# A hybrid attention layer on eight cores: three key tiles side by side at the start, and compression halves spread one by one

### What does this kernel compute?

```python
h = rms_norm(x, attn_norm_g)                       # x: 512 x 2048, float32
(q_n, kc_n, vc_n, ks_n, vs_n, kw_n, vw_n, g_n,
 q_f, k_f, v_f, f_l, m_a, m_b) = split(h @ w_in)
...
def compress_tokens(kv, pos, w1, w2):              # blocks of 32 tokens, every 16
    blocks = concatenate([ch[:, :-1], ch[:, 1:]], axis=2) + pos
    return gelu(flat(blocks) @ w1) @ w2
...
merged = sigmoid(m_a) * (nsa_attention(...) @ w_branch_nsa) + sigmoid(m_b) * (fox_attention(...) @ w_branch_fox)
x = x + merged @ w_out
u, v = split(rms_norm(x, ffn_norm_g) @ w_up)
x = x + (gelu(causal_dwconv(u)) * v) @ w_down
return rms_norm(x, final_norm_g)
```

### What does the change do?

Three key tiles, where there were two, go side by side through the quarters of `h`; the order of the first eight half tiles follows from it. The first quarter of `x` is loaded in two pieces with a semaphore each. The half tiles of the compression, which stood in the list two together behind each of key tiles 4 to 7, stand one at a time behind key halves, and the last two key halves with any have one ahead of the own halves and one behind. Key tiles 4 and 5 wait for one and two evicted tiles instead of three and four. The matmuls of the norm's row stand behind all four first key tiles instead of behind three and a half.

```diff
-KV_ORDER = [("key", i_) for i_ in range(4)]
-for i_ in range(4):
-    KV_ORDER += [("key", 4 + i_), ("cmp", i_)]
-KV_ORDER += [("val", i_) for i_ in range(N_VAL)]
...
-HALVES = [("key", 0, 0), ("key", 1, 0), ("key", 0, 1), ("key", 1, 1)] + both([("key", 2), ("key", 3)])
...
+SIDE = 3
+HALVES = [("key", i_, h_) for h_ in range(2) for i_ in range(SIDE)] + both([("key", 3)])
+wide_halves_ = both([("key", 4 + i_) for i_ in range(4)] + [("val", i_) for i_ in range(N_VAL)])
+own_halves_, cmp_halves_ = both(("own", j_) for j_ in range(EARLY_OWN)), both(("cmp", i_) for i_ in range(N_C1))
+CMP_BEHIND = {1: 1, 2: 1, 3: 1, 4: 1, 5: 2, 6: 2}
+for n_, half_ in enumerate(wide_halves_):
+    filler_ = own_halves_[n_ * len(own_halves_) // len(wide_halves_):(n_ + 1) * len(own_halves_) // len(wide_halves_)]
     HALVES.append(half_)
...
+    if CMP_BEHIND.get(n_, 0) >= 1:
+        HALVES.append(cmp_halves_.pop(0))
+    HALVES += filler_
+    if CMP_BEHIND.get(n_, 0) == 2:
+        HALVES.append(cmp_halves_.pop(0))
...
-RX_AT = 7
+RX_AT = 8
...
+            if half == 0 and i == 2:
+                pe.wait_ge(c1_ok, 1)
...
-                pe.wait_ge(key_kept, i - 1)
+                pe.wait_ge(key_kept, i - 1 if i >= FRONT + 2 else i - FRONT + 1)
...
-            for i in range(2):
-                n = 2 * (quarter // 2) + i
+            for i in range(SIDE):
+                n = SIDE * (quarter // 2) + i
...
-        run(4, RX_AT)
+        run(2 * SIDE, RX_AT)
...
-        for i in range(4):
+        act.dma_start(x32[:, 0:2, :], all_x[:, 0:2, :]).then_inc(x_in[0], 16)
+        act.dma_start(x32[:, 2:4, :], all_x[:, 2:4, :]).then_inc(x_in0_rest, 16)
+        for i in range(1, 4):
...
         run(0, 1)
         x_high(0)
-        run(1, 2)
+        run(1, 3)
         x_high(1)
         x_high(2)
-        run(2, 3)
+        run(3, 4)
         x_high(3)
-        run(3, 4)
+        run(4, 6)
         own_high()
-        run(4, 5)
         square(TOK)
         square(0)
-        run(5, 6)
+        run(6, 7)
         square(1)
-        run(6, 7)
         square(2)
         square(3)
```

More of the change, by code:

```diff
@@ L68, in both @@
     return [(kind, i, half) for kind, i in chunks for half in range(2)]
-HALVES = [("key", 0, 0), ("key", 1, 0), ("key", 0, 1), ("key", 1, 1)] + both([("key", 2), ("key", 3)])
[L73 to L77, removed]
-    HALVES.append(half_)
-    if half_[0] != "cmp":
-        HALVES += own_halves_[n_ * len(own_halves_) // wide_:(n_ + 1) * len(own_halves_) // wide_]
-        n_ += 1
+SIDE = 3
[5 more added lines that the diff above has]
+    filler_ = own_halves_[n_ * len(own_halves_) // len(wide_halves_):(n_ + 1) * len(own_halves_) // len(wide_halves_)]
+    HALVES.append(half_)
+    if CMP_BEHIND.get(n_, 0) >= 1:
[3 more added lines that the diff above has]
+        HALVES.append(cmp_halves_.pop(0))
+assert not cmp_halves_
 EARLY_END = len(HALVES)
@@ L350, in build @@
     x_in = [sem(f"x_in{i}") for i in range(4)]
+    x_in0_rest = sem("x_in0_rest")
     ring1_in = [sem(f"ring1_in{b}") for b in range(RING1 + MORE1)]
@@ L833, in x_high @@
             for k in range(4 * i, 4 * i + 4):
+                if k == 2:
+                    act.wait_ge(x_in0_rest, 16)
                 A(h_hi[:, k, :], x32[:, k, :], ACT.Copy, scale=cols[:, C_ATTN + k:C_ATTN + k + 1]).then_inc(h_hi_ok, 1)
@@ L1133, in _ @@
         V.tensor_copy(r_sb[:, 512:R_LEN], pb[5][0:HEADS, 0:R_LEN - 512]).then_inc(r_ok, 1)
-        run(5, 7)
+        run(6, 7)
         dve.wait_ge(sqt_ok, TOK + 1)
```

### Where does the old version spend its time?

The page is one execution under the profiler, slowest core; times in us unless marked ns, Lnnn a source line. Parts: engine busy times, 40 slices in busy tenths (PEclk is TensorE's granted clock), DMA queues, the critical chain, the costliest instruction groups (busy, mean ns, idle before and its releaser), DMA issues.

```text
span 1118.3 us, 12194 instructions; the slowest of 8 cores (1085.7 to 1118.3 us)
## 1 busy us (share of the span) xinstructions
PE 1032.3 (92%) x4572; PEld 684.3 (61%) x4572; DVE 713.0 (64%) x971; ACT 605.5 (54%) x763; POOL 15.4 (1%) x32
## 2 busy tenths in 40 slices
PE   4889998999999999989987999899999998999895
PEld 3666777777777788645555565555555554555453
DVE  2561222343333333477877998799989888878886
ACT  3731322343333322366665887787777676667674
POOL 1100000000000000000000000000000000000000
PEclk9977877999999999989998999899999999999998
DMA  8830645444555332599994899999999999999992
GB/s 266 239 130 21 159 140 171 138 147 167 169 160 174 124 99 81 132 323 311 296 293 175 291 327 329 338 340 333 336 338 334 335 343 336 331 341 335 333 356 93
DMA packets 50453, 270.77 MB, mean 242 GB/s; under 512 B 6263, under 2 KB 6519, under 8 KB 28185
## 3 DMA queue, kind: packets, MB, share of 16 engines
q1 hardware_dynamic: 46976, 256.40, 69.5%
q10 hardware_dynamic: 1805, 9.68, 2.8%
q0 software_dynamic: 1616, 3.94, 1.5%
HBM read 269.43 MB, written 0.56 MB: 241 GB/s over the span
## 4 chain that ended last, share of the span: by engine, by line
PE 57%; DMA 30%; DVE 7%; ACT 3%; issue 2%; SPq 0%; ACTq 0%; DVEq 0%; POOLq 0%
DMA ring<-in_w_up_v 18%; PE bank L467 14%; PE bank L468 13%; PE bank L469 13%; DMA ring<-in_w_own 5%; PE bank L536 4%; PE bank L538 4%; PE bank L537 4%; DVE w_lo L1248 3%; DMA bias<-after_dram 3%; DMA x<-in_x_all 3%; PE bank L499 2%; DVE w_lo L1085 1%; DMA ring<-in_w_key 1%; ACT w_hi L953 1%
## 5 line engine op out<-in xcount | busy, mean ns | idle before, releaser
L1248 DVE TENSOR_TENSOR w_lo<-ring,w_hi 128x1024 fp32r<-128x1024 f32 x328 | 384.9, 1220 | 58.1 <-ACT w_hi L953 56.3
L953 ACT ACTIVATE w_hi<-ring 128x1024 fp32r<-128x1024 f32 x328 | 332.8, 1052 | 71.7 <-PE bank L469 31.7
L1085 DVE TENSOR_TENSOR w_lo<-ring,w_hi 128x1024 fp32r<-128x1024 f32 x152 | 185.0, 1221 | 233.6 <-ACT w_hi L844 232.9
L844 ACT ACTIVATE w_hi<-ring 128x1024 fp32r<-128x1024 f32 x152 | 158.2, 1055 | 264.8 <-PE bank L469 94.8
L467 PE MATMUL bank<-w_hi,ho_hi 128*66 128x512 f32 (+1 forms) x608 | 251.6, 414 | 22.7 <-DVE w_lo L1085 17.4
L468 PE MATMUL bank<-w_lo,ho_hi 128*66 128x512 f32 (+1 forms) x608 | 242.5, 399 | 0.0
L469 PE MATMUL bank<-w_hi,ho_lo 128*66 128x512 f32 (+1 forms) x608 | 242.3, 399 | 0.0
L467 PEld LDWEIGHTS bank<-w_hi,ho_hi 128*66 128x66 f32 (+1 forms) x608 | 84.2, 139 | 91.0 <-DVE w_lo L1085 25.5
L467 PE MATMUL bank<-h_hi,w_hi 128*128 128x512 f32 x256 | 108.3, 423 | 29.1 <-DVE h_lo L1080 15.3
L469 PEld LDWEIGHTS bank<-w_hi,ho_lo 128*66 128x66 f32 (+1 forms) x608 | 83.8, 138 | 59.3 <-issue 2.1
L468 PEld LDWEIGHTS bank<-w_lo,ho_hi 128*66 128x66 f32 (+1 forms) x608 | 84.3, 139 | 54.3 <-issue 5.6
(11 more groups left out here) (200 smaller groups left out, 813.1 us busy)
## 6 DMA issues: line engine op xcount, KB each, us to landing
ring<-in_w_own SPq DMA_DIRECT2D x96, 512.0 KB, 6.7
ring<-in_w_up_u SPq DMA_DIRECT2D x44, 1024.0 KB, 30.9
ring<-in_w_up_v SPq DMA_DIRECT2D x44, 1024.0 KB, 32.5
ring<-in_w_down SPq DMA_DIRECT2D x44, 1024.0 KB, 32.8
ring<-in_w_key SPq DMA_DIRECT2D x32, 512.0 KB, 4.9
ring<-in_w_out SPq DMA_DIRECT2D x16, 1024.0 KB, 18.7
ring<-in_w_val SPq DMA_DIRECT2D x24, 512.0 KB, 4.5
ring<-in_w_bra SPq DMA_DIRECT2D x8, 1024.0 KB, 13.4
```

The lines of the kernel that those rows point to most:

```text
L844: A(w_hi[b][:], ring1[slot][:], ACT.Copy).then_inc(kv_hi, 1)
L953: A(w_hi[b][:], ring2[slot][:, HALF * (n % 2):HALF * (n % 2) + HALF], ACT.Copy).then_inc(late_hi, 1)
L1085: V.tensor_tensor(w_lo[b][:], ring1[ring1_slot(n)[0]][:], w_hi[b][:].bitcast(F32), ALU.subtract).then_inc(kv_lo, 1)
L1248: V.tensor_tensor(w_lo[b][:], ring2[slot][:, HALF * (n % 2):HALF * (n % 2) + HALF], w_hi[b][:].bitcast(F32), ALU.subtract).then_inc(late_l ...
```

### How fast was the old version?

| what | before |
|---|---|
| time, median of 3 runs | 1111.24 us (1109.89 to 1118.97) |
| the profiled execution | 1120.31 us, span of its slowest core 1118.3 us |
| spans of the eight cores | 1085.7 to 1118.3 us |
| TensorE matmul | 1032.3 us, 92% of the span |
| VectorE | 713.0 us, 64% |
| ScalarE | 605.5 us, 54% |
| main hardware DMA queue | 256.40 MB, 69.5% of the DMA engines' span |

### Did it help?

Run time went up by 0.84%.

The changed kernel takes 1118.72 us (median of 20 runs, 1115.29 to 1127.76) against 1111.64 us beside it: ratio 1.0084, interval [1.0063, 1.0105]. It is slower by 0.8%, where 1100 us had been predicted.

A forecast was written before the change was run, and what follows sets the result against it. TensorE was taken to bound the first 500 us, transfers from 700 us on. 5 us net at the front, 3.1 us ahead of the values, 1.5 us of gaps and 1.5 us of clock, together 11 of 1111, gave 1100 us (1092 to 1111).

The forecast's parts named there:

- TensorE bounds the first 500 us: Early stage: TensorE is the limit, and time won there moves the whole later transfer stream forward.
- Spreading the compression halves: Stage before the values: a key half between last compression half and values saves 3.1 us, plus 1.5 us of gaps.
- the 3.1 us ahead of the values: TensorE's wait ahead of the first value matmul, 3.1 us, claimed to be taken away.
- 1.5 us of gaps: Gaps from 140 to 160 us, TensorE busy 18.09 of 20 us: about 1.5 us claimed to go.
- 1.5 us of clock: Matmuls behind a gap run at 0.43 us, the 1.2 GHz level; fewer gaps should give back 1.5 us.
- Two loads of x's first quarter: Kernel start: loading the first quarter in two pieces should end TensorE's first wait some 2.5 us sooner, an estimate.
- 5 us net up to the key tiles: Front: 2.5 us from the first wait and 3 us from the third key tile, partly held up, taken as 5 us net.
- the wait of 4.4 us for compression tokens: First 220 us: TensorE waits 4.4 us; key tile 4 now waits for one token tile instead of three.
- the other side: Eight single compression halves drop the clock eight times, idling before the norms' row grows: 1124 us; slower by over 1%: 0.08.

### Why was the prediction wrong?

The main cause is the order of the compression halves. The kernel multiplies these straight from a ring of three buffers, so each holds its place until TensorE has used it, and the third half behind it can't be loaded before. Set one by one, three of them have a key half in that third place with 2.8 to 3.1 us of TensorE's work between, where its load and split take 6.4 to 8.7 us (core 5 of the changed kernel). The old order, pairs, had 6.9 us of work there. With this order alone put into the kernel before, cores end 11.2 us later (1106.1 against 1094.9 us; these ends are means over the slower core of each pair of neighbouring cores, at one granted clock, since pairs that are granted about 0.8 from 40 to 200 us end 11 to 19 us later in every kernel tried). The whole change cost 14.3 us by the same measure on another chip. With the pairs put back and one small load moved off ScalarE's queue, cores end 13.3 us earlier than the changed kernel's on the same chip. With the changed order kept but the compression halves in two buffers of their own, TensorE was busy 79.97 of 80 us in that stage on core 1, and waited at most 1.0 us on any core.

Point by point:

- That TensorE bounds the first 500 us, and that what is won or lost there reaches the end, held as far as a loss goes. The last value matmul came 10.3 us later (355.2 against 344.9 us on cores at one clock), and these cores ended 11.5 us later (1106.3 against 1094.8 us). Whether a gain would reach the end was not seen.
- "Spreading the compression halves takes away the 3.1 us ahead of the values, 1.5 us of gaps and 1.5 us of clock" is the step that failed. The 3.1 us did go, and with them the 1.2 GHz matmuls at the start of the values. But the gaps grew. From the end of the gate matmuls (near 100 us) to the first value matmul the stage took 80.0 instead of 69.7 us. On core 0 it grew by 10.5 us: 5.7 us of that is idle time (three waits of 11.8 us in all, against 2.6 us and the 3.5 us ahead of the values), and 24 matmuls behind the three waits at 0.43 instead of 0.23 us make some 4.8 us more. The forecast looked at what stands between a compression half and the values; it never asked which half stands three places behind it in the ring, though the chain of waits of the kernel before already had 6.52 and 7.43 us of load right behind compression halves. The 1.5 us of gaps and 1.5 us of clock were also read from a core at the lower clock (0.76 and 18.09 us busy from 140 to 160 us); core 0 of the same execution shows 1.00 and 19.40 us there, so there was little to win.
- "Two loads of x's first quarter end the first wait 2.5 us sooner" failed. The first matmul came at 18.2 instead of 14.7 us. ScalarE now had twelve loads to issue and not eleven, and the twelfth held it for 3.3 to 5.1 us. The Trainium skill, "DMA: Bandwidth & Descriptors", section "Issuing engines are not separate DMA queues", calls the time that it takes to initiate a DMA usually small relative to the DMA itself. Here that time was 0.70 us for the last of eleven loads and 4.33 us for the twelfth, which took 38.1 us from its issue to its landing. The trace agrees, as this is a ninth of the DMA, and yet TensorE's start waited for it. With that load moved the start was back at 14.6 us, but no earlier than before: the second piece of x came at 18.18 us on core 5, where the whole quarter had been in use from 12.26 us. The Trainium skill, "Perfetto Trace Analysis", section "DMA Optimizations", says that splitting may pay if the DMA engines are generally idle; here their share from 10 to 20 us was 0.98 to 1.02, and the split brought TensorE's start no gain.
- "5 us net up to the key tiles" failed as a size: the gate matmuls ended at 102.8 us instead of 100.4 us, and at 101.4 us with the compression in pairs and the start at 14.6 us, so the front won nothing by there. The late start is not the reason, as only 0.3 us of its 3.6 us is left at that point. The change also put the matmuls of the norm's row behind all of the fourth key tile: they began at 69.4 us instead of 62.5 us (mean over cores 0, 1 and 4 to 7), and VectorE, which was ready, stood idle for them, 6.7 to 7.5 us on every core. So the wait of 4.4 us for compression tokens became one of 4.58 us for the split of key tile 4's first half, which VectorE does behind the eviction of the first key tile. The forecast had TensorE idle ahead of this row, and not the row itself late.
- A slower outcome was named as the other side, at 1124 us, with different causes: eight single compression halves would drop the clock eight times, and TensorE would idle ahead of the norm's row. That the measured 1118.72 us is near it is luck. On core 0 of the changed kernel the matmuls at 0.43 us stand behind the three waits only, once the start is over, and TensorE did not wait for the row. With the compression halves in buffers of their own the stage was shorter than before (71.5 against 77.2 us, cores at the lower clock), though the eight single halves stood where the change puts them. A small part of the rival may be true: from 85 to 105 us, where one compression half now stands ahead of the short gate matmuls, six cores fell to a clock of 0.83 to 0.91 without any wait, worth at most the 1.4 us by which the gate matmuls end earlier with the pairs (101.4 against 102.8 us).

What stays open: why the second piece of x lands so late was not tried, nor was the norm's row put back to its old place. Whether three key tiles side by side make the lower clock more frequent can't be told, since the same kernel showed it in none of 80 pairs of cores in one set of runs and in 28 of 32 in another.

### What carries over to other kernels?

Before a stage is interleaved more finely, follow the buffer ring: for each item that keeps its place until its use, look at the item one ring length behind it, and put the work between the two against the time of its load and its preparation. Here 6.9 us of work left waits of about 1 us (0.60 to 1.07 us on core 0), and 2.8 to 3.1 us left waits of 3.55 to 4.55 us on the same core. A new small load on an engine's queue can hold that engine's own work, so its last issue has to be looked at as well as its first.

### What did the runs show of the hardware that was not expected?

ScalarE issued eleven loads in 8 to 11 us and was held 3.3 to 5.1 us by the twelfth, on all eight cores. Once the twelfth was given to GpSimd's queue, ScalarE's first work began at 8.8 to 11.2 us instead of 12.3 to 14.9 us.

Pairs of neighbouring cores can be granted about 0.8 for some 150 us: core 1 of the run with own buffers for the compression halves shows 0.79 and 0.81 from 100 to 180 us at a TensorE busy share of 1.00. This lies between the two levels of the clock, and the matmuls show it: on a core of the kernel before that was granted 0.80 they came 0.26 us apart, against 0.23 us on the others and 0.43 us at the 1.2 GHz level. Pairs with it ended 11.7 to 13.9 us later in the kernel before. The Trainium skill, "TensorE: Matmul & The Clock Gate", section "Part 1: The HAM clock gate", tells of a peak-current limiter that takes the clock of a whole die to 13/16, which would be this 0.81. The runs here show it by pairs of cores within one die: in one execution of the changed kernel cores 4 and 5 had a mean clock of 0.946 and 0.944, and cores 6 and 7 of the same die 0.971 and 0.963.

After a gap of 5.58 us matmuls ran at the 1.2 GHz level (0.43 us each, as at 158.05 us on core 5 of the changed kernel). On core 0 the three gaps of 11.8 us in all were followed by 24 such matmuls, which adds some 4.8 us to the price of the gaps; the three gaps of 0.60 to 1.07 us in the kernel before were followed by none.
